# Front and ramp orders of a hybrid decoder step: token tiles first in SyncE's queue, weight splits in TensorE's order, two embeddings ahead of the sum of squares

**Profile.** The page is one execution under the profiler, slowest core; times in us unless marked ns, Lnnn a source line. Parts: engine busy times, 40 slices in busy tenths (PEclk is TensorE's granted clock), DMA queues, the critical chain, the costliest instruction groups (busy, mean ns, idle before and its releaser), DMA issues.

```text
span 1216.2 us, 21935 instructions
## 1 busy us (share of the span) xinstructions
PE 1188.5 (98%) x8060; PEld 1142.6 (94%) x8060; DVE 730.3 (60%) x1246; ACT 544.1 (45%) x875; POOL 198.5 (16%) x305
## 2 busy tenths in 40 slices
PE   4999999999999999999999999999999999999998
PEld 3789999999999999999999999999999999979998
DVE  6858584857668585867758744444444354475442
ACT  5244463737364563736353333333333343345342
POOL 3233141504123150503122000000000400000000
PEclk8999999999999999999999999999999999999999
DMA  9714333332433434332445465554545964424551
GB/s 231 191 53 117 97 98 105 90 103 80 131 96 98 113 84 117 91 104 79 122 116 171 122 173 145 148 152 141 155 138 156 253 189 138 138 71 132 160 160 49
DMA packets 279770, 155.37 MB, mean 128 GB/s; under 512 B 7717, under 2 KB 275661, under 8 KB 279076
## 3 DMA queue, kind: packets, MB, share of 16 engines
q1 hardware_dynamic: 272528, 139.65, 41.0%
q0 software_dynamic: 7056, 15.17, 5.0%
q10 hardware_dynamic: 148, 0.04, 0.0%
HBM read 149.45 MB, written 5.61 MB: 127 GB/s over the span
## 4 chain that ended last, share of the span: by engine, by line
PE 93%; DVE 3%; DMA 2%; ACT 1%; issue 0%; POOL 0%; SPq 0%; ACTq 0%; DVEq 0%; POOLq 0%
PE acc L1529 19%; PE acc L1530 19%; PE acc L1531 18%; PE wide L1531 5%; PE wide L1530 5%; PE wide L1529 5%; PE wide L1548 2%; PE wide L1695 2%; PE wide L1688 2%; PE wide L1618 1%; PE wide L1903 1%; PE wide L1655 1%; DMA pt<-in_p_sample 1%; PE wide L1661 1%; PE wide L1743 1%; PE wide L1666 1%
## 5 line engine op out<-in xcount | busy, mean ns | idle before, releaser
L1017 DVE TENSOR_TENSOR wl<-wraw,wh 128x1024 fp32r<-128x1024 f32 x256 | 313.7, 1230 | 219.7 <-ACT wh L682 212.1
L682 ACT CAST wh<-wraw 128x1024 fp32r<-128x1024 f32 x256 | 266.8, 1047 | 246.5 <-PE acc L1531 153.6
L1529 PE MATMUL acc<-hh,wh 128*128 128x320 f32 (+1 forms) x1084 | 362.1, 334 | 2.7 <-DVE wl L1017 2.7
L1530 PE MATMUL acc<-hl,wh 128*128 128x320 f32 (+1 forms) x1084 | 336.6, 311 | 0.0
L1531 PE MATMUL acc<-hh,wl 128*128 128x320 f32 (+1 forms) x1084 | 336.2, 310 | 0.0
L1529 PEld LDWEIGHTS acc<-hh,wh 128*128 128x128 f32 x1084 | 204.7, 189 | 6.7 <-issue 3.2
L1530 PEld LDWEIGHTS acc<-hl,wh 128*128 128x128 f32 x1084 | 204.5, 189 | 3.4
L1531 PEld LDWEIGHTS acc<-hh,wl 128*128 128x128 f32 x1084 | 203.9, 188 | 0.0
L1529 PE MATMUL acc<-x1h,wh 128*128 128x320 f32 x256 | 82.5, 322 | 0.4 <-DVE x1l L1486 0.4
L1529 PE MATMUL acc<-mh,wh 128*128 128x320 f32 x256 | 80.6, 315 | 0.0
L1531 PE MATMUL acc<-x1h,wl 128*128 128x320 f32 x256 | 79.1, 309 | 0.0
(11 more groups left out here) (361 smaller groups left out, 2178.9 us busy)
## 6 DMA issues: line engine op xcount, KB each, us to landing
wraw<-in_w_in SPq DMA_DIRECT2D x160, 512.0 KB, 3.8
wraw<-in_w_branch SPq DMA_DIRECT2D x32, 512.0 KB, 4.0
wraw<-in_w_out SPq DMA_DIRECT2D x32, 512.0 KB, 4.0
wraw<-in_w_ple_gate SPq DMA_DIRECT2D x32, 512.0 KB, 4.1
xt<-in_x_prompt SPq DMA_DIRECT2D x2, 1024.0 KB, 6.9
S0n<-in_state_wkv POOLq DMA_DIRECT2D x64, 32.0 KB, 4.3
out<-so POOLq DMA_DIRECT2D x16, 128.0 KB, 2.8
xt<-in_x_prompt POOLq DMA_DIRECT2D x2, 1024.0 KB, 7.6
```

The source lines that it names most:

```text
L682: A.copy(wh[:, slot, :], wraw[:, slot, :]).then_inc(s["hi_ready"], 1)
L1017: V.tensor_tensor(wl[:, slot, :], wraw[:, slot, :], wh[:, slot, :].bitcast(F32), ALU.subtract).then_inc(s["lo_ready"], 1)
L1529: M.matmul(out[:, 0:width], wh[:, slot, wcol], hi, start=first, stop=False)
L1530: M.matmul(out[:, 0:width], wh[:, slot, wcol], lo, start=False, stop=False)
```

**Starting point.**

- time, median of 3 runs: 1218.7 us (1217.64 to 1219.46)
- profiled execution: its time: 1217.77 us
- its span: 1216.2 us
- PE busy: 1188.5 us (98%)
- DVE busy: 730.3 us (60%)
- ACT busy: 544.1 us (45%)
- POOL busy: 198.5 us (16%)
- share of PE in the chain that ended last: 93% (DVE 3%, DMA 2%, ACT 1%)
- TensorE clock granted, mean: 0.997

**Reference program.**

```python
def _rmsnorm(x, g):
    y = x * rsqrt(mean(x * x, -1) + 1e-6)
    return y * g

h = _rmsnorm(x, norm_pre)
z = h @ w_in                                   # 2048 x 10240
z_rkv = z_rkv + (z_rkv_prev - z_rkv) * mu_rkv  # token shift
dh = h_prev - h
xw = h + dh * mu_lora[0]
xa = h + dh * mu_lora[1]                       # two low-rank maps, rank 96
decay = exp(-DECAY_SCALE * sigmoid(w0 + tanh(xw @ w1) @ w2))
a = sigmoid(a0 + (xa @ a1) @ a2)
...                                            # RWKV-7 scan -> y_a, causal pooling -> y_b
m = sigmoid(gate_a) * (y_a @ w_branch[0]) + sigmoid(gate_b) * (y_b @ w_branch[1])
x = x + _rmsnorm(m @ w_out, norm_post)
x = x + sigmoid(x @ w_ple_gate) * (p @ w_ple)
```

**Modification.** Four things are moved, and none is removed. The four loads of row parameters leave SyncE's queue, where they stood between the first and the second token tile, and are issued from GpSimd's queue after its two small memsets. `wl` of chunk 1 is subtracted after `hl` piece 1 instead of piece 3, and `wl` of chunk 3 directly after chunk 2's instead of behind `dh`. Embeddings 0 and 1 are run before the matmul of the sum of squares, and TensorE's wait for `o2_ready` stands behind the eighth embedding.

```diff
@@ sync @@
             sp.dma_start(cf[:, 0:N_CF_FIRST], const_f[:, 0:N_CF_FIRST]).then_inc(s["const_in"], 16)
-            row = 0
-            for v in (norm_pre[0].rearrange("(q p) -> q p", p=P), norm_post[0].rearrange("(q p) -> q p", p=P),
-                      mu_lora[0].rearrange("a (q p) -> (a q) p", p=P)[0:32, :], pool_scale[0].rearrange("(q p) -> q p", p=P)):
-                n = v.shape[0]
-                sp.dma_start(rows[row:row + n, 1, :], v).then_inc(s["rows2_in"], 16)
-                row += n
             sp.dma_start(xt[:, 1, :], x_prompt[0, P:TP, :]).then_inc(s["x_in1"], 16)
@@ gpsimd @@
             gp_.memset(stat[:, 3:4], 1.0).then_inc(s["filled"], 1)
+            row = 0
+            for v in (norm_pre[0].rearrange("(q p) -> q p", p=P), norm_post[0].rearrange("(q p) -> q p", p=P),
+                      mu_lora[0].rearrange("a (q p) -> (a q) p", p=P)[0:32, :], pool_scale[0].rearrange("(q p) -> q p", p=P)):
+                n = v.shape[0]
+                pool.dma_start(rows[row:row + n, 1, :], v).then_inc(s["rows2_in"], 16)
+                row += n
@@ vector @@
                                 hh[:, 4 * c * TS:4 * (c + 1) * TS].bitcast(F32), ALU.subtract).then_inc(s["h_split"], 1)
-                if c == 0:
-                    split_lo(0, 0)
-            split_lo(0, 1)
+                if c < 2:
+                    split_lo(0, c)
             split_lo(0, 2)
+            split_lo(0, 3)
 ...
             dve.wait_ge(s["dh_done"], 4 + NB + 3)
-            split_lo(0, 3)
@@ tensor @@
-            pe.wait_ge(s["sacc_ready"], KT)
-            pe.wait_ge(s["xT_ready"], KT + 2)
-            M.matmul(B[5][:, 0:T], meand, sacc[:, :], start=True, stop=True).then_inc(s["ssq_ps"], 1)
 ...
-            pe.wait_ge(s["o2_ready"], KT)
 ...
             pe.wait_ge(s["map_in"], 16 * (3 + EMB))
+            pe.wait_ge(s["xT_ready"], KT + 2)
             for i in range(FRONT):
+                if i == 2:
+                    pe.wait_ge(s["sacc_ready"], KT)
+                    M.matmul(B[5][:, 0:T], meand, sacc[:, :], start=True, stop=True).then_inc(s["ssq_ps"], 1)
                 embedding(i)
             for k in range(KT + LAG):
                 if k + FRONT < EMB:
                     embedding(k + FRONT)
+                if k == 0:
+                    pe.wait_ge(s["o2_ready"], KT)
```

**Effect.** Change in run time: -0.47%.

| | before | after |
|---|---|---|
| time, median | 1218.7 us (5 runs, 1217.64 to 1222.38) | 1212.17 us (5 runs, 1211.9 to 1214.36) |
| ratio | | 0.9953 (0.9942 to 0.9964) |
| profiled execution: time | 1217.77 us | 1212.07 us |
| its span | 1216.2 us | 1210.5 us |
| PE busy | 1188.5 us | 1188.3 us |

The kernel became faster by 0.47%, and the span of the profiled execution by 5.7 us. TensorE's busy time is unchanged; what went is idle time.

The account below looks back on a forecast made before the run. TensorE was taken to carry nearly the whole span, so only its idle stretches could be won: front and ramp 1.8 + 1.3 = 3.1 us, gate stage 1.4 us, sum 4.5 us, from 1218.7 to 1214.2 us, range 1211.8 to 1217.0 us.

Parts of the forecast that it names:

- the front: Start of the kernel: second token tile issued 1.85 us sooner, transfer still 8.8 us, so VectorE's normalisation moves about 1.8 us.
- the ramp: First weight chunks: both TensorE waits for `wl`, 2.7 us, go; only VectorE's idle before `xw` is gained, about 1.3 us.
- the gate stage: Before the sum-of-squares matmul: two embeddings fill TensorE's idle 1.6 us, less perhaps 0.2 us, gaining 1.4 us.
- the forecast's way to a slower end: Start: row loads land at 15 us instead of 8, costing about 5 us against 2.7 gained: 1221 us; slower 0.04.
- The new wait for `xw`: After chunk 4: TensorE waits about 1 us for VectorE's first `xw`, replacing part of the old waits.

**Why the prediction was right, and where single steps were off.**

The forecast was 1214.2 us, 4.5 us less than before, as a sum of 3.1 us at the front and in the ramp and 1.4 us in the gate stage; the measured time is 1212.17 us (ratio 0.9953, 0.9942 to 0.9964), and 1213.46 us (0.9960, 0.9947 to 0.9974) when the same kernel was measured again. That the second difference is again 4.5 us (1217.98 less 1213.46) is luck, as the terms below show.

The main cause is three idle stretches of TensorE, in a kernel that TensorE bounds, each filled or shortened by an order. In the profiles the span fell by 5.7 us: 1.95 us because the first chunk starts earlier, 1.57 us because VectorE subtracts `wl` of chunk 3 before `dh`, 1.86 us because two embeddings fill the wait for the sum of squares. With one part alone the kernel had ratios of 0.9989 (front), 0.9987 (ramp) and 0.9986 (gate stage); their product is 0.9962, inside the intervals of both measurements of the whole, so nothing speaks against the parts adding.

- **The front (forecast 1.8 us).** The step was: the second token tile is issued 1.85 us sooner, its transfer still takes 8.8 us, and everything behind it follows. The size came out right: with only the front undone the kernel took 1215.27 us, beside 1213.46 us in the same rounds, 1.81 us more. That it agrees so closely is luck: with the front alone changed the gain was 1.3 us (ratio 0.9989, 0.9981 to 0.9998), and the intervals of the other two runs overlap. The step in between did not hold. Issued at 1.9 us, the tile landed (ScalarE, which waited for it, began its squares) at 9.4 to 12.2 us in six traces, which is 7.5 to 10.3 us after its issue; issued at 3.8 to 4.0 us it landed at 12.6 to 13.2 us in four. Chunk 0 began at 23.13 to 24.88 us in the five traces with the row loads on GpSimd's queue, and at 25.19 to 25.84 us in the four with them in front of the tile, so a single pair of traces can show anything from 0.3 to 2.7 us. And where it landed early the rest could not follow: in the profiled execution it landed 2.76 us sooner (12.59, now 9.83 us), but chunk 0 began only 1.95 us sooner, because VectorE was busy with the first tile's columns until 13.0 us, as before the change, and took up the second tile's rows only then (13.19 us), though their statistics were ready at 12.16 us. Of the forecast's way to a slower end, late row parameters, there was a trace: TensorE's transpose of them moved from 8.14 to 10.24 us and now stands in the chain that ended last. But the first tile's rows are ready only at 10.3 us, so this cost the first columns 0.10 us (11.52, now 11.62 us) and not 5 us. With the row loads on SyncE's queue behind the tile the transpose came at 11.63 us, the first columns at 12.95 us, and chunk 0 at 24.97 us although the tile had landed at 9.42 us. The Trainium skill, "DMA: Bandwidth & Descriptors", section "Queues, rings and completion order", says that the transfer engines take turns between the queues that have work, while descriptors of one queue are taken up in order. The three placings agree: 8.14 to 8.29 us in front of the tile, 10.14 to 11.16 us on GpSimd's queue, 11.63 us behind the tile in its queue.

- **The ramp (forecast 1.3 us).** The step was that both of TensorE's waits for a lower part of the weights (`wl` of chunks 1 and 3), 2.7 us, go, but that VectorE's first `xw` (the input of the low-rank map) then binds, so that only VectorE's idle 1.10 us for `zsh` and 0.31 us for `wh` are gained. It held: from chunk 0 to `xw` took 23.09 us before and 21.52 us after, a gain of 1.57 us, and 21.53 to 21.56 us in every other trace whose `wl` of chunk 3 came before `dh`. The new wait for `xw` was forecast as about 1 us and measured 0.46 us, because TensorE spent time at the lower clock instead: it began chunk 0 with a multiplication every 0.27 us, and 19 such steps passed before the clock rose to one every 0.15 us, against 11 before the change. In the second trace of the same kernel there were 12, TensorE waited 0.68 us for VectorE's `kS` and 0.45 us for `xw`, and the stretch was 21.55 us all the same. That shows VectorE as what binds here. What the forecast did not see is that only one of the two moved subtractions matters in this stretch. With chunk 1's put back it was still 21.53 us (that kernel took 1214.92 us; why this is 1.5 us above the 1213.46 us of the whole change stays open, as the ramp gives no cause for it). With chunk 3's put back it was 24.64 us, longer than before the change, because TensorE, which had come to chunk 3 earlier, idled 1.86 us and then had a granted clock of 0.58 and 0.56 in two windows of 2 us, where before the change an idle 1.32 us left it at 1.00; that kernel took 1216.4 us. The levels are 1.2 and 2.4 GHz. The Trainium skill, "TensorE: Matmul & The Clock Gate", section "What's actually happening", says that a gate passes half or all of the clock's pulses by how busy TensorE has been; the windows with only these two levels and mixtures of them agree.

- **The gate stage (forecast 1.4 us).** The step was: 1.6 us of idle time filled, the sum held back by 0.6 us, perhaps 0.2 us of that paid at the first `x1l` (the lower part of the tokens that the gate tiles multiply). This term was under-sized: 1.86 us. The whole gap between the last output tile and the sum is 1.75 us in the timeline (1072.97 to 1074.72 us), more than the 1.6 us in the list of waits, and the sum's own two multiplications, which no longer follow a wait, hold TensorE for 0.53 us instead of 0.65 us. The sum was held back by 0.40 us (2.15 us behind the output tiles instead of 1.75 us), and nothing was paid at `x1l`: it was ready at 1078.06 us and TensorE took it at 1078.16 us. That is a margin of 0.1 us; what a third embedding in front would do wasn't tried.

- **What no step had.** Between the first `xw` multiplication and the end of the output tiles the two profiled executions differ by another 0.33 us (1024.69, now 1024.36 us). In the trace before, TensorE's weight load waited 0.36 us for the load of `p_sample`; in the one after, it did not wait. In six of the ten traces TensorE itself waited 0.9 to 2.0 us for it near 962 us, and both profiled executions compared here happen to be without. This wait, and what the clock makes of it, is where single spans scatter: the same stretch took 1024.34 to 1024.37 us in three traces without any wait, 1025.36 to 1025.72 us behind waits of 0.9 to 1.1 us, and 1026.34 us behind one of 1.90 us that left the granted clock at 1.00. Behind waits of 1.92 and 2.01 us the granted clock fell to 0.50, and the stretch took 1028.27 and 1027.94 us. Everything behind the output tiles repeats within 0.1 us among traces with the same gate stage. The executions without a trace can't be told apart in this way, so for the medians this is the likeliest reason, and not a shown one, why the gain is 5.7 us by the ratio (6.5 us by the medians) in the first measurement and 4.9 us (4.5 us) in the second. Why the load comes late in some executions and not in others wasn't tried.

**What to carry to other kernels.**

Where an engine waits, ask what bounds the path behind the wait before the wait is counted as gain: of 2.7 us for `wl` only 1.57 us came back, since VectorE's next product stood behind it, and one of the two moves gained nothing in that stretch. An idle stretch can cost more than its length: in three traces TensorE's clock fell behind one of about 2 us. Parts of a span are compared from one event to the next (chunk 0 to `xw` was the same within 0.04 us in six traces), while whole spans differed by microseconds through landings that the change does not touch. Here small loads in front of a large one in its queue put off its issue by 1.85 us; behind it, or on another queue, the last of them landed 6.9 to 7.9 us after its issue instead of 4.8 us.

**What the runs showed of the hardware.**

TensorE's clock fell to the lower level behind an idle 1.86 us in the ramp and behind idle stretches of 1.92 and 2.01 us near 962 us, and did not behind 1.90 us at that same place in a fourth trace, nor behind 1.32 to 1.38 us in the ramp; so the length of the gap alone does not decide it. With the fall in the ramp, chunk 0 to `xw` took 1.55 us longer than before the change, where TensorE had waited longer in sum (2.7 us, against 1.86 us) and the clock had stayed; near 962 us the traces with the fall took 1.6 and 1.9 us longer than the one without. At the start of chunk 0 the clock was at the lower level in every trace, for another 11 to 19 steps of 0.27 us. A transfer of 1 MB issued at 1.9 us, with the loads around it in the same order, took 7.5 to 10.3 us in five executions. The last of the four loads of 4 to 16 KB landed 4.8 us after its issue when all four were in front of the tile in its queue (3.34 to 8.14 us), 6.9 to 7.9 us after it on GpSimd's queue (3.27 us to 10.14 and 11.16 us), and 7.4 us after it behind the tile (4.22 to 11.63 us).
